# A decoder layer with 32 experts: mixer output computed in exchanged form, routed from there, and x transposed before it is normalised

## The edit

Four things. (1) x is transposed as it comes from HBM, not after its normalisation; ScalarE and VectorE multiply by g_mix on the way out of PSUM and also keep x itself transposed (`xT_sum`). The factor 1/rms of each token is applied later, where u, q, k and v leave PSUM, by VectorE, from a table of rows that one more matmul makes (`rstd_rows`). The gains come as rows and are transposed. The first w_in unit comes in four parts. (2) `mix` holds the w_out chunk stationary and moves the activations, so the output has channels on the partitions; VectorE adds the kept x there, the router reads the sum directly, with g_ffn multiplied into its weights by GpSimd, and the sums of squares come from matmuls with ones. (3) The sum is turned back to token rows by 16 products with the identity, and stays in the PSUM banks to which the experts add; the four products `add_x` are gone. (4) w_ple is kept in `g_final` and `w_pool` and no longer in `bias_area`. Of its products, two pairs stay ahead of the experts and two pairs go between gate and up of the first quad. The early loads move with the buffers: `bias_area` and `attn_area` are filled sooner, `x_sb` after x is turned back, and two of the four parts of unit 6 (`g_final`, `w_pool` and an end of `pool_area`), which GpSimd's queue asked for once all scores were made, are asked for after the last product of w_ple. The router's weights come in rows of 16 and 32 bytes.

```diff
--- before.py
+++ after.py
-PLE_BANKS = ((5, 4), (6, 5))
+PLE_BANKS = ((5, 4), (6, 7))
...
-        w_ple_sb = bias_area[:, :].rearrange("p (c n) -> p c n", c=2)
+        w_ple_sb = ((g_final[:, 0:512], g_final[:, 512:1024]),
+                    (w_pool[:, :, :].rearrange("p g n -> p (g n)"), pool_area[:, 2816:3328]))
...
+        gain_rows = attn_area[0:16, 2048:2176]
+        x_raw = attn_area[:, 0:2048].rearrange("p (t n) -> p t n", t=TILES)
+        scratch_x = qk_area[:, 0:1024]
+
+        xT_sum = x_sb[:, :, :].rearrange("p t (c s) -> p (t c) s", s=SEQ)
+        xT_squares = h_sb[:, :, :].rearrange("p t (c s) -> p (t c) s", s=SEQ)
+        square_sums = routing[:, 192:448]
+        rstd_diag = qk_area[:, 1024:1280]
+        rstd_rows = attn_area[:, 2048:2304]
...
+        w_in = a["w_in"][0].rearrange("(i c p) n -> i p c n", i=W_IN_UNITS, c=2)
...
-                sp.dma_start(x_sb[:, t, :], x_dram[t]).then_inc(x_in[t], 16)
-            sp.dma_start(ident, a["consts"][:, 0:P]).then_inc(ident_in, 16)
-            with nc.allow_non_contiguous_dma(reason="512 pairs of values"):
-                sp.dma_start(gains[:, 0, :].rearrange("p (i c) -> p i c", c=2),
-                             a["g_mix"][0].rearrange("(i p c) -> p i c", i=4, c=2)).then_inc(gains_in, 16)
-
+                sp.dma_start(x_raw[:, t, :], x_dram[t]).then_inc(x_in[t], 16)
             sp.sem_inc(ring_free, RING)
 
             def load_w_in(i):
-                sp.dma_start(unit(i), w_in[i]).then_inc(slot_in[i], 16)
-
-
-            sp.dma_start(unit(0)[:, 0:2048], w_in[0][:, 0:2048]).then_inc(w_in_first, 16)
-            sp.dma_start(unit(0)[:, 2048:], w_in[0][:, 2048:]).then_inc(slot_in[0], 16)
+                sp.dma_start(unit(i).rearrange("p (c n) -> p c n", c=2), w_in[i]).then_inc(slot_in[i], 16)
+
+
+            for lo, hi, arrived in ((1536, 2048, w_in_u), (0, 1024, w_in_qk)):
+                sp.dma_start(unit(0)[:, lo:hi], w_in[0][:, 0, lo:hi]).then_inc(arrived, 16)
+            sp.dma_start(unit(0)[:, 2048:], w_in[0][:, 1, :]).then_inc(slot_in[0], 16)
             sp.dma_start(consts[:, P:], a["consts"][:, P:C_KEPT]).then_inc(consts_in, 16)
             sp.dma_start(v_area[0:BUCKETS, 0:SEQ], a["consts"][0:BUCKETS, C_KEPT:]).then_inc(bucket_in, 16)
             sp.dma_start(rel_bias[:, :], a["rel_bias"]).then_inc(bucket_in, 16)
             for i in range(1, W_IN_UNITS):
                 load_w_in(i)
+            sp.dma_start(unit(0)[:, 1024:1536], w_in[0][:, 0, 1024:1536]).then_inc(w_in_v, 16)
...
+            with nc.allow_non_contiguous_dma(reason="rows of 16 and 32 bytes, five thousand"):
+                sp.dma_start(r1_sb.rearrange("p (c g) -> p c g", c=8), a["w_r1"][0].rearrange("(c p) g -> p c g", p=P)
+                             ).then_inc(route_in, 16)
+                for g in range(GROUPS):
+                    sp.dma_start(r2_sb[:, g, :].rearrange("p (c e) -> p c e", c=8),
+                                 a["w_r2"][0, g].rearrange("(c p) e -> p c e", p=P)).then_inc(route_in, 16)
+
             in_ring = [u for u in range(STEP_UNITS) if u not in EARLY]
             load_step(0, 0, slot_in, ring_free, 0, in_ring[:RING], "first")
 
-            sp.wait_ge(squared, squares(1, 1) + 2)
-            load_early(sp, 1, (0,), second_early_in)
-            sp.wait_ge(logitsT_ps, 1)
+            sp.wait_ge(scored, HEADS)
+            load_early(sp, 1, (3,), second_early_in)
+            sp.wait_ge(attn_ps, HEADS)
+            load_early(sp, 1, (0, 1), second_early_in)
+            sp.wait_ge(mix_ps, 2 * TILES)
             load_early(sp, 1, (2,), second_early_in)
-            sp.wait_ge(ple_ps, 2 * TILES)
-            load_early(sp, 1, (1, 3), second_early_in)
-
-            for t in range(TILES):
-                sp.wait_ge(x_added, 2 * t + 2)
-                load_early(sp, 2, (t,), third_early_in_sp)
+            sp.wait_ge(x_ps, TILES)
+            load_early(sp, 2, (0, 1), third_early_in_sp)
...
+            act.dma_start(ident, a["consts"][:, 0:P]).then_inc(ident_in, 16)
+            act.dma_start(gain_rows[0:8, :], a["g_mix"][0].rearrange("(c p) -> c p", c=8)).then_inc(gains_in, 16)
+            act.dma_start(gain_rows[8:16, :], a["g_ffn"][0].rearrange("(c p) -> c p", c=8)).then_inc(gains_in, 16)
             act.wait_ge(vec, 1)
             load_table(ACT.Sqrt)
+            act.wait_ge(gains_ps, 1)
+            act.copy(gains[:, 0:4:3, :], psum[:, 4, 0:16].rearrange("p (g c) -> p g c", g=2)).then_inc(gains_ready, 1)
+            act.wait_ge(gains_ready, 1)
+            for t in range(TILES):
+                turned_out(0, t, 2 * t, hT)
+            for t in range(TILES):
+                act.copy(xT_sum[:, 0:4, t * P:(t + 1) * P], psum[:, 2 * t, :].rearrange("p (c s) -> p c s", c=4)
+                         ).then_inc(kept_act, 1)
             for half in range(2):
-                square(0, 0, half, half_of(x_sb, 0, half), x_in[0], 16)
+                square(0, 0, half, half_of(x_raw, 0, half), x_in[0], 16)
             for t in range(TILES):
                 root_of(0, t)
-            act.wait_ge(inverted, 2)
-            act.activation(h_sb[:, 1, :], x_sb[:, 1, :], ACT.Copy, scale=rstd[:, 1:2]).then_inc(scaled[1], 1)
-            act.wait_ge(gains_in, 16)
-            for t in range(TILES):
-                turned_out(0, t, 2 * t, hT)
             load_table(ACT.Exp)
...
+            for b in range(2 * TILES):
+                act.wait_ge(summed, b + 1)
+                act.activation(xT_squares[:, 2 * b:2 * b + 2, :], xT_sum[:, 2 * b:2 * b + 2, :], ACT.Square
+                               ).then_inc(squared, 1)
+            act.wait_ge(mix_ps, 2 * TILES)
+            act.copy(pT, psum[:, 5, :].rearrange("p (c t) -> p c t", c=2)).then_inc(pT_sb, 1)
+            act.wait_ge(sums_ps, 1)
+            act.copy(square_sums, psum[:, 4, 0:SEQ]).then_inc(sums_sb, 1)
+            act.wait_ge(mean_ps, 1)
+            act.activation(root[:, 2:4], psum[:, 4, SEQ:SEQ + TILES], ACT.Sqrt, scale=1.0 / (SLOTS * D),
+                           bias=eps[:, 0:1]).then_inc(rooted, TILES)
+            load_table(ACT.Exp)
+
+            act.wait_ge(inverted, 4)
+            for t in range(TILES):
+                act.wait_ge(x_ps, t + 1)
                 for half in range(2):
-                    square(1, t, half, half_of(h_sb, t, half), summed, 2 * t + 2)
-                root_of(1, t)
-            load_table(ACT.Exp)
-
-            for t in range(TILES):
-                act.wait_ge(turned_ps, 4 + 2 * t + 2)
-                act.wait_ge(inverted, 2 + t + 1)
-                act.activation(h_sb[:, t, :], h_sb[:, t, :], ACT.Copy, scale=rstd[:, 2 + t:3 + t]).then_inc(normed, 1)
+                    act.activation(interleaved(h_sb[:, t, :], half),
+                                   psum[:, 2 * t + half, :].rearrange("p (q c) -> p q c", c=8), ACT.Copy,
+                                   scale=rstd[:, 2 + t:3 + t]).then_inc(normed, 1)
...
+            pool.dma_start(g_final[:, :], w_ple[:, 0, :]).then_inc(w_ple_in, 16)
+            for half in range(2):
+                pool.dma_start(w_ple_sb[1][half], w_ple[:, 1, 512 * half:512 * half + 512]).then_inc(w_ple_in, 16)
+
+            def by_router_gain(source, n):
+
+                return source.rearrange("p (c e) -> p c e", c=8), gains[:, 3, :].unsqueeze(2).broadcast_to([P, 8, n])
+
+            pool.wait_ge(route_in, 16 * (3 + GROUPS))
+            pool.wait_ge(gains_ready, 1)
+            pool.tensor_tensor(router[:, :, 0:GROUPS], *by_router_gain(r1_sb, GROUPS), ALU.mult).then_inc(router_ready, 1)
+            for g in range(GROUPS):
+                lo = GROUPS + g * GROUP_EXPERTS
+                pool.tensor_tensor(router[:, :, lo:lo + GROUP_EXPERTS], *by_router_gain(r2_sb[:, g, :], GROUP_EXPERTS),
+                                   ALU.mult).then_inc(router_ready, 1)
...
             load_early(pool, 0, (2, 3), first_early_in)
-            pool.dma_start(w_ple_sb, w_ple).then_inc(w_ple_in, 16)
+
+            pool.wait_ge(ple_ps, 2 * TILES)
             load_early(pool, 2, (2, 3), third_early_in)
...
+            dve.wait_ge(gains_ready, 1)
+            for t in range(TILES):
+                turned_out(0, t, 2 * t + 1, hT)
+            for t in range(TILES):
+                dve.tensor_copy(xT_sum[:, 4:8, t * P:(t + 1) * P],
+                                psum[:, 2 * t + 1, :].rearrange("p (c s) -> p c s", c=4)).then_inc(kept_vec, 1)
             dve.wait_ge(x_in[1], 16)
-            dve.tensor_tensor_reduce(h_sb[:, 1, :], x_sb[:, 1, :], x_sb[:, 1, :], 1.0, 0.0, ALU.mult, ALU.add,
+            dve.tensor_tensor_reduce(h_sb[:, 1, :], x_raw[:, 1, :], x_raw[:, 1, :], 1.0, 0.0, ALU.mult, ALU.add,
                                      sum_sq[:, 3:4]).then_inc(squared_vec, 1)
             base_of(0, 0)
+            dve.wait_ge(ident_in, 16)
             for t in range(TILES):
                 invert(0, t)
-                if t == 0:
```

(184 more changed lines are left out.)

86 lines of the change are left out of this document (33 added, 53 removed).

## What the kernel has to compute

```python
h = rms_norm(x, g_mix)                            # x: 256 tokens x 1024
q, k, v, u = split(h @ w_in)                      # w_in: 1024 x 2048, 512 columns each
a = moba_attention(q, k, v, rel_bias)             # 8 heads x 64, causal, one block of 256
b = causal_pool_mixer(u, w_pool, pool_scale)      # 4 groups x 128
x = x + concat(a, b) @ w_out                      # w_out: 1024 x 1024
# top-1 of 4 groups, then top-2 of its 8 experts; each expert: silu(h @ w_gate) * (h @ w_up) @ w_down
x = x + hier_moe(rms_norm(x, g_ffn), w_r1, b_r1, w_r2, b_r2, w_gate, w_up, w_down)
x = x + (p @ w_ple) * sigmoid(rms_norm(x, g_ple) @ w_ple_gate)
out = rms_norm(x, g_final)
```

## Where the time went without the edit

| | before |
|---|---|
| median of 3 runs | 599.43 us (598.91 to 600.58) |
| profiled execution | 598.75 us |
| its span in the profile | 596.9 us |
| PE busy | 443.2 us (74%) |
| PEld busy | 216.2 us (36%) |
| ACT busy | 83.6 us (14%) |
| DVE busy | 68.8 us (12%) |
| POOL busy | 22.4 us (4%) |
| DMA | 223.75 MB, mean 375 GB/s |
| chain that ended last | PE 48%, DMA 42%, DVE 2%, SyncE's queue 2%, ACT 2% |

### Profiler output for the unedited kernel

The page is one execution under the profiler, slowest core; times in us unless marked ns, Lnnn a source line. Parts: engine busy times, 40 slices in busy tenths (PEclk is TensorE's granted clock), DMA queues, the critical chain, the costliest instruction groups (busy, mean ns, idle before and its releaser), DMA issues.

```text
span 596.9 us, 6305 instructions
## 1 busy us (share of the span) xinstructions
PE 443.2 (74%) x2664; PEld 216.2 (36%) x2664; DVE 68.8 (12%) x193; ACT 83.6 (14%) x212; POOL 22.4 (4%) x40
## 2 busy tenths in 40 slices
PE   8999999999867566656575646674676566957993
PEld 7887555552322123213221312141123221513561
DVE  2002221440100010001000000000000000200006
ACT  5002133531010001000100010000000100102135
POOL 0107102000000000000000000000000000000000
PEclk9999999999998688867877888688877986999998
DMA  8997968659999999999999999999999999999901
GB/s 340 394 325 281 388 246 298 232 179 410 424 422 430 426 429 427 425 431 426 429 427 426 430 426 430 427 428 430 426 430 423 426 429 426 412 395 373 364 31 70
DMA packets 36921, 223.75 MB, mean 375 GB/s; under 512 B 4920, under 2 KB 13792, under 8 KB 26528
## 3 DMA queue, kind: packets, MB, share of 16 engines
q1 hardware_dynamic: 35328, 217.87, 88.9%
q0 software_dynamic: 1568, 5.52, 2.6%
HBM read 222.32 MB, written 1.06 MB: 374 GB/s over the span
## 4 chain that ended last, share of the span: by engine, by line
PE 48%; DMA 42%; DVE 2%; SPq 2%; issue 2%; ACT 2%; DVEq 0%; ACTq 0%
DMA ring<-in_w_down 20%; PE psum L1259 14%; DMA ring<-in_w_up 12%; DMA ring<-in_w_gate 9%; PE psum L1018 7%; PE psum L1239 5%; PE psum L1062 4%; PE psum L1438 4%; PE psum L1212 3%; PE psum L1022 2%; PE psum L1339 2%; SPq L360 1%; PE psum L1161 1%; PE psum L1406 1%; DMA x_sb<-in_x 1%
## 5 line engine op out<-in xcount | busy, mean ns | idle before, releaser
L1259 PE MATMUL psum<-ring,bias_area 128*32 128x512 f32 x1088 | 155.8, 729 | 111.4 <-DMA ring<-in_w_down 50.5
L1259 PEld LDWEIGHTS psum<-ring,bias_area 128*32 128x32 f32 x1088 | 40.5, 129 | 202.9 <-issue 200.5
L1018 PE MATMUL psum<-hT,ring 128*128 128x256 f32 x192 | 42.0, 380 | 0.8 <-ACT hT L450 0.8
L1212 PEld LDWEIGHTS psum<-pool_area,h_sb 128*128 128x128 f32 x256 | 32.6, 205 | 18.0 <-issue 18.0
L1018 PEld LDWEIGHTS psum<-hT,ring 128*128 128x128 f32 x192 | 36.3, 190 | 6.3 <-ACT hT L450 1.0
L1212 PE MATMUL psum<-pool_area,h_sb 128*128 128x128 f32 x256 | 34.5, 292 | 3.8 <-issue 3.8
L1339 PE MATMUL psum<-qk_area,pool_area 128*128 128x512 f32 x56 | 25.7, 601 | 6.3 <-DVE qk_area L897 6.3
L1438 PE MATMUL psum<-ring,bias_area 128*128 128x512 f32 (+1 forms) x80 | 29.5, 512 | 1.0 <-ACT bias_area L587 1.0
L1062 PE MATMUL psum<-ring,hT 128*128 128x512 f32 x64 | 29.6, 598 | 0.0
L1239 PE MATMUL psum<-ring,bias_area 128*32 128x512 f32 x208 | 24.1, 595 | 1.5 <-DVE bias_area L715 0.9
L450 ACT ACTIVATE bias_area<-psum,gains 128x128 f32<-128x128 f32 x32 | 9.2, 368 | 102.1 <-PE psum L1212 102.1
(11 more groups left out here) (194 smaller groups left out, 329.3 us busy)
## 6 DMA issues: line engine op xcount, KB each, us to landing
ring<-in_w_down SPq DMA_DIRECT2D x32, 2048.0 KB, 16.8
ring<-in_w_gate SPq DMA_DIRECT2D x31, 2048.0 KB, 19.3
ring<-in_w_up SPq DMA_DIRECT2D x30, 2048.0 KB, 18.5
ring<-in_w_in SPq DMA_DIRECT2D x3, 2048.0 KB, 17.5
ring<-in_w_out SPq DMA_DIRECT2D x2, 2048.0 KB, 10.7
ring<-in_w_ple_gate SPq DMA_DIRECT2D x4, 1024.0 KB, 16.6
ring<-in_w_in SPq DMA_DIRECT2D x2, 1024.0 KB, 7.4
x_sb<-in_x SPq DMA_DIRECT2D x2, 512.0 KB, 3.6
```

The lines of the kernel that those rows point to most:

```text
L1018: return pe.matmul(psum[:, chunk_bank[m], half:half + SEQ], w[c // 2][:, c % 2, P * m:P * m + P], hT[:, c, :], start=(c == 0 and m % 2 == ...
L1212: last = pe.matmul(psum[:, 6 + half, P * (c % 4):P * (c % 4) + P], eighths(h_sb, t, c), select[:, t, :, :], start=(t == 0), stop=(t == 1))
L1259: last = pe.matmul(psum[SLOTS * e:SLOTS * e + SLOTS, bank, :], lhsT[:, SLOTS * e:SLOTS * e + SLOTS], slots[e][:, lo:lo + 512], start=start ...
```

## A guess before measuring

Experts were taken as bound by DMA weight loading, with TensorE setting the pace before them. Release 5.3 us sooner, less 1.2 and 1.3, gave 2.8 us off 599.4: 596.6 us, 8 times in 10 between 592.8 and 601.0.

## Measured

New time over old: 1.0082, so slower.

The changed kernel takes 606.21 us, median of 9 runs (602.09 to 606.74), beside 600.18 us for the kernel before in the same 9 rounds (598.91 to 602.65). The ratio is 1.0082 with a 95% interval of 1.0062 to 1.0102: slower by 0.8%. The profiled execution took 606.22 us.

What follows compares the result with a forecast made beforehand.

Steps and rivals of the forecast that it cites:

- Given back in the first quad: First quad: TensorE waits for late-requested unit 6 parts, DMA dry 1 to 2 us (1.3 summed); 0.5 MB moved later costs 1.2.
- The end moves with the moment at which the first slot of the ring is released: Weight ring: experts run at DMA pace, so the end follows the first expert slot's release, the second gather at 132.2 us.
- The start gains 2.7 us: Start: projection begins at about 8.6 us instead of 11.35, without squares, root and scaling; extra 1/rms product gives back 0.4.
- From the first addition of x to the second gather: After the mixer: direct routing, fewer w_ple products and no add_x, less some 4 us turning back; 20.3 us instead of 23.3.
- The mixer products cost the same in either form: Mixer: its products should cost the same in either form, so no gain or loss.
- The slower way: Ahead of the experts: small router rows fill DMA room, units arrive late; with unit 6's wait about 602 us; slower overall 0.15.

## Afterwards

### Why the prediction was wrong

Main cause of the slower kernel: the last parts of unit 6, the third of four up units of the first quad (four experts done together), are asked for too late. With the change they share their buffers with w_ple, whose last products stand between gate and up of the first quad, so GpSimd's queue can ask for them only at 141.25 us, where it asked near 93 us before. The last part landed at 149.1, TensorE stood still for 4.6 us, and no slot of the weight ring was released meanwhile. The 1 MB of the parts lost its place in the DMA's idle time, and the DMA, which sets the pace from there to the last quad, was short of work: it moved 6.8 MB between 140 and 160 us in place of 8.3. Shown from both sides: with that dependence cut and all else left, the changed kernel is 0.3% faster than the one before (ratio 0.9968, 0.9946 to 0.9989), and its last quad begins its down products 4.4 us sooner than with the change as it is; with the late request alone added to the kernel before, that one is 1.0% slower (ratio 1.0102, 1.0067 to 1.0138) and begins them 6.1 us late. The whole change costs 0.8%.

The forecast was 596.6 us, 0.5% faster, at most 601.0 in its range; measured were 606.2. Its steps:

- *Given back in the first quad: 1.3 us for a dry DMA and 1.2 us for 0.5 MB that move later, 2.5 us in all.* This is the step that failed. Both terms were named, so the mechanism was seen, but both were far too small. The parts of unit 6 are 1 MB, 2.4 us at 415 GB/s. The DMA lacks another 1.5 MB, 3.6 us, in two gaps: 0.6 MB behind the wait for unit 6, for which the forecast had a term, and 0.9 MB behind the w_ple products themselves, for which it had none: 3.7 us of TensorE's time between gate and up held back the third release to 142.0 us, with only 2 MB asked for since 134.75. Together they give back 6.0 us.
- *The end moves with the moment at which the first slot of the ring is released.* Only in part. It holds while TensorE goes on to release slots faster than the DMA fills them. The release came 2.9 us sooner (129.3 for 132.2 us) and the kernel got slower, because the next releases were held back.
- *The start gains 2.7 us, less 0.4 for one more product, so that the release comes 5.3 us sooner.* Too large: the start gained 0.8 us, and the release 2.9. The gain rows landed at 6.04 us, later than x, and the 16 transposes of x took 0.21 us each and not 0.13, as TensorE had only 8 filler matmuls behind it and then 1.3 us of idleness. With 12 fillers they took 0.13 us each, in one execution, and the projection began at 9.8 us in place of 10.5.
- *From the first addition of x to the second gather 20.3 us in place of 23.3.* Nearly so: 20.7 us (108.6 to 129.3). Routing directly from the sum that has channels on the partitions shortens this path as forecast.
- *The mixer products cost the same in either form.* Right: 29.8 us in 128 records of 256 columns, 29.6 us in 64 of 512.
- *The slower way: the small rows of the router weights fill the DMA's room and, with the wait for unit 6, give about 602 us.* The part on the rows is refuted. Those rows alone, added to the kernel before, give a ratio of 0.9998 (0.9971 to 1.0024); they use 2.8 us of DMA time that was idle. The wait for unit 6 was real and longer than the 1 to 2 us for which the forecast let the DMA run dry.

With the measured sizes the forecast's own sum is 2.9 us won and 6.0 given back, 3.1 us slower instead of 2.8 faster. The first down slice of the last quad starts 3.8 us late; the 0.7 us between the two figures are not traced further.

That is about half of the 7.5 us between the profiled executions. The other 3.8 us come behind that slice, where TensorE's granted clock was 0.66 in place of 1.00 over 15 us; the forecast had no term for it. A kernel that differs from the one before only by small rows showed the same low clock and a slice of 3.64 us in one execution, whose span was 3.9 us longer, so this can meet either kernel. The times hint that it meets the changed one more often: of 25 executions of the kernel before that were timed beside the experiments, 19 took 598.6 to 600.6 us and 6 took 601.7 to 603.6; of 9 of the changed one, 4 took 602.1 to 604.7 and 5 took 606.2 to 606.7. Most of these were not traced, and 9 are few, so how much of the 0.8% the clock makes up in the median stays open, and so does whether the late bytes make it likelier. The lowest times, 602.1 us after and 598.6 us before, are 3.5 us apart, which is about what the missing bytes cost. The Trainium skill, "TensorE: Matmul & The Clock Gate", section "HAM oscillation — how this bites in real kernels", says that waits for the next weights can bring the array's clock back to its lower level, so that the work behind them starts slow. The trace agrees: the slow slice followed a wait of 2.5 us for its weights, the clock was 0.50 behind the wait of 4.6 us for unit 6, and the slice with filler matmuls in its wait took 1.93 us. A wait does not always do it, though: of two waits of 3.2 us for up units in the last quad of the kernel before, one was followed by products of 1.92 us and the next by products of 3.54.

### What to carry to other kernels

Where weights stream through a ring and the DMA sets the pace, an early start of the engine that uses them is worth only what it lets the DMA move: compare each step between two releases with the DMA time of the unit asked for (7.2 and 9.1 us here, against 4.9). When a buffer is given another use, follow the request for what comes into it next: a load that was asked for 50 us ahead of its use can end up 3 us ahead of it. Test such a suspicion from both sides, by cutting the dependence in the new kernel and by adding it to the old one, and read in the trace when the last stretch of work begins: that moment was free of the 3.8 us that came and went with the clock here.

### What the runs showed of the hardware

- The granted clock in the rows doesn't tell all at the start: it reads 1.00 from 6 to 9 us in the changed kernel, yet 128-column transposes took 0.21 us each, and 0.13 us each behind a longer row of fillers (one execution).
- Five thousand rows of 16 and 32 bytes took only 2.8 us of the 16 DMA engines' time.
- A granted clock of 0.66 over 15 us behind a wait for weights went with 3.8 to 3.9 us more span. It was there in one execution with the change and in one without it.
- A wait of 4.6 us for weights was followed by 3 us at a granted clock of 0.50 (149.5 to 152.5 us), and one of 7.1 us by 0.50 from 148 to 157 us.
